# PEER stage of a hybrid transformer layer: the query projections of heads 2 to 7 move from ahead of the expert stream into it

## The reference, cut to the part that the change touches

Per token, eight heads choose 16 of 16,384 experts each by product keys; each chosen expert contributes one dot product with its row of `u`, a Gelu, a gate weight, and its row of `v`.

## Time and profile before

| what | value |
|---|---|
| time, median of 3 runs | 971.76 us (971.53 to 1024.8) |
| span of the profiled execution, slowest core | 972.8 us |
| span of the eight cores | 951.0 to 972.8 us |
| TensorE busy | 799.3 us (82%) |
| VectorE busy | 572.5 us (59%) |
| ScalarE busy | 301.8 us (31%) |
| GpSimd busy | 199.6 us (21%) |
| gathers, DMA queue 0 | 136.34 MB, 42.8% of 16 engines' span |
| mean DMA rate of the span | 216 GB/s |

### The profile page before, as it was taken

How to read it: one execution, slowest core, us unless ns; L and a number is a source line. 1 busy time by engine, 2 the same in 40 slices (tenths; PEclk the granted TensorE clock), 3 DMA queues, 4 the chain that set the end, 5 groups by cost and what they waited for, 6 DMA issues and landing times. The chain is left out here.

```text
span 972.8 us, 10144 instructions; the slowest of 8 cores (951.0 to 972.8 us)
## 1 busy us (share of the span) xinstructions
PE 799.3 (82%) x3084; PEld 516.5 (53%) x3084; DVE 572.5 (59%) x997; ACT 301.8 (31%) x497; POOL 199.6 (21%) x176
## 2 busy tenths in 40 slices
PE   7998999999999989899885768667776656666686
PEld 5767788888888747557675523222232222222234
DVE  4576666675765646758847354637666656544343
ACT  5334422322313145787411212121222111111123
POOL 6524100000000000000003023343434323333320
PEclk8999999999999999999988878878779879898799
DMA  8402201101100769947989499999999999999990
GB/s 226 148 22 87 87 22 44 44 23 44 44 1 1 255 224 304 310 190 260 328 307 314 155 313 326 327 325 319 332 323 337 314 326 322 319 332 318 311 335 23
DMA packets 29542, 210.17 MB, mean 216 GB/s; under 512 B 4240, under 2 KB 4592, under 8 KB 9648
## 3 DMA queue, kind: packets, MB, share of 16 engines
q0 software_dynamic: 19264, 136.34, 42.8%
q1 hardware_dynamic: 10224, 73.18, 22.3%
HBM read 208.96 MB, written 0.54 MB: 215 GB/s over the span
## 5 line engine op out<-in xcount | busy, mean ns | idle before, releaser
L1678 PE MATMUL peer_expert_acc<-peer_rows,peer_diagonal 128*128 128x512 f32 x512 | 277.8, 704 | 125.3 <-ACT peer_diagonal L1743 122.7
L1620 POOL DMA_INDIRECT peer_rows<-in_peer_uv,peer_expert x128 | 147.6, 1153 | 689.6 <-DVE peer_expert L1826 411.2
L1678 PEld LDWEIGHTS peer_expert_acc<-peer_rows,peer_diagonal 128*128 128x128 f32 x512 | 113.4, 228 | 289.0 <-issue 289.0
L1841 DVE SCALAR_TENSOR_TENSOR peer_rows<-peer_rows,peer_h 128x1024 f32<-128x1024 f32 x128 | 154.7, 1225 | 129.0 <-DMA peer_rows<-in_peer_uv,peer_expert 127.0
L360 PE MATMUL banks<-split_input,prefix_w_hi 128*128 128x512 f32 x320 | 91.0, 406 | 6.7 <-DVE split_input L702 5.3
L360 PE MATMUL prefix_odd_banks<-split_input,prefix_w_hi 128*128 128x512 f32 x320 | 90.7, 405 | 0.0
L1738 ACT ACTIVATE peer_hidden<-peer_hidden 128x4 f32<-128x4 f32 (+1 forms) x38 | 7.8, 205 | 242.9 <-DVE peer_rows L1841 242.8
L751 DVE SCALAR_TENSOR_TENSOR prefix_conv<-prefix_padded,prefix_taps,prefix_conv 128x1024 f32<-128x1024 f32 x60 | 77.1, 1285 | 6.5 <-DVE prefix_padded_c L731 0.4
L360 PEld LDWEIGHTS banks<-split_input,prefix_w_hi 128*128 128x128 f32 x320 | 60.1, 190 | 24.1 <-issue 10.3
L360 PEld LDWEIGHTS prefix_odd_banks<-split_input,prefix_w_hi 128*128 128x128 f32 x320 | 59.9, 188 | 16.9 <-issue 3.3
L360 PE MATMUL banks<-split_input,prefix_w_lo 128*128 128x512 f32 x160 | 50.9, 399 | 0.0
(11 more groups left out here) (330 smaller groups left out, 1061.5 us busy)
## 6 DMA issues: line engine op xcount, KB each, us to landing
stream<-in_w_stream SPq DMA_DIRECT2D x25, 2048.0 KB, 12.9
prefix_w_raw<-in_w_xbc SPq DMA_DIRECT2D x24, 512.0 KB, 3.3
prefix_staging<-in_x_t SPq DMA_DIRECT2D x8, 512.0 KB, 7.8
peer_rows<-in_peer_uv,peer_expert POOLq DMA_INDIRECT x128, 11.7
prefix_b_nat<-scratch_rel_row POOLq DMA_DIRECT2D x1, 1536.0 KB, 9.4
experts_keys<-in_peer_keys SPq DMA_DIRECT2D x1, 1024.0 KB, 9.5
halo_h<-in_w_ple SPq DMA_DIRECT2D x1, 1024.0 KB, 12.5
experts_gain_row<-in_ffn_gain_row SPq DMA_DIRECT2D x1, 512.0 KB, 10.7
```

Of the source, the lines that this page charges most:

```text
L1620: pool.indirect_dma_start(rows[:, r, :], None, a["peer_uv"], bass.IndirectOffsetOnAxis(ap=expert[:, slot:slot + 1], axis=0)).then_inc(gath ...
L1678: mm = pe.matmul(expert_acc[:, half, :], diagonal[:, slot % DIAGONALS, :], rows[:, slot % RING, D + half * HALF:D + (half + 1) * HALF], st ...
L1841: dve.scalar_tensor_tensor(out=u, in0=u, scalar=1.0, in1=h[:], op0=ALU.mult, op1=ALU.mult, accum_out=hidden[:, slot:slot + 1]).then_inc(do ...
```

```diff
-        PIECES = {8 + n: divmod(n, 4) for n in range(8)}
+        AHEAD = 2
+
+        PIECES = {(PEER_HEADS - AHEAD) * TOP // QUAD - 2 + n: divmod(n, 4) for n in range(8)}
...
             pe.wait_ge(experts.arrived, experts.all)
-            for head in range(PEER_HEADS):
+            for head in range(AHEAD):
                 queries(head)
                 scores(head)
             for slot in range(SLOTS):
+                head, at = divmod(slot, TOP)
+                if at == 0 and head + AHEAD < PEER_HEADS:
+                    queries(head + AHEAD)
+                    scores(head + AHEAD)
                 if slot == TOP:
                     embed()
...
-            for head in range(PEER_HEADS):
+            def keep_scores(head):
                 act.wait_ge(queried, head + 1)
                 if head >= 2:
                     act.wait_ge(scored, head - 1)
...
                 act.activation(score[:, head, :, :], score_acc[:, head % 2, :, :], ACT.Copy,
                                scale=root[:, 0:1]).then_inc(score_kept, 1)
+
+            for head in range(AHEAD):
+                keep_scores(head)
             for n, slots in enumerate(ROUNDS):
                 first, end = slots[0], slots[-1] + 1
+                if first % TOP == 0 and first // TOP + AHEAD < PEER_HEADS:
+                    keep_scores(first // TOP + AHEAD)
                 if first == 2 * TOP:
...
-                if head + 2 < PEER_HEADS and at // QUAD < len(ROUTE):
+                if head + AHEAD < PEER_HEADS and at // QUAD < len(ROUTE):
...
-                    ROUTE[at // QUAD](head + 2)
+                    ROUTE[at // QUAD](head + AHEAD)
```

## The result

The changed kernel takes 981.61 us (median of 4 runs, 978.41 to 985.6), the kernel before beside it 973.66 us. The ratio is 1.0087, 95% interval 1.0044 to 1.013. In some executions the cores of one half of the chip show a lower granted clock and the time is longer whatever the kernel (1024.8 us in one of the four of before); ratios and intervals leave these out.

What follows compares the result with a forecast made beforehand. The prediction took the gathers to bound the kernel, so only idle DMA time counts: about 10 us gained at the stage's start, about 13 us lost where heads begin, so 975 us, range 962 to 987.

Steps and rivals of the forecast that it cites:

- That gathers bound the stage, and only idle DMA time can be won or lost: Where the change acts, 600 to 700 us: DMA engines 99% busy at 325 GB/s, every compute engine with idle time.
- About 10 us gained by the earlier start: Start of the stage: first round about 16 us earlier, near 535.5; about 3 of 13 us idle DMA time stay.
- the 13 us taken to be there before: Idle DMA time at the stage's start: 36% of 540 to 550 us and 94% of 550 to 560.
- About 13 us lost at the heads' starts: Slots 16, 32, 48, 64, 80: DMA dry 3 to 4 us each; second gate chunk fills the first, four count.
- The delay of the round: Where heads begin: query and score matmuls, two copies, then Exp and Gelu table loads delay the round about 6 us.
- the reserve: At head 2's start: four gathers in flight, worth about 12.5 us of DMA from 653.1; next issued at about 666.5.
- The sum: Whole kernel: -10 + 13, so 975 us, within 2%; chance of within 2% 0.89.
- The way to a gain: Strongest other side: all 13 us won, gathers in flight cover delays, about 959 us; faster by over 2% given 0.02.

## Why the prediction was right in its outcome and off in its sizes

**Main cause.** The change loses where heads begin. Queries, two copies, scores, an Exp and two ScalarE table loads follow one another there, and the head's first round waits for all of them: over the eight cores 9.8 to 10.7 us between the matmuls of two rounds, where it was 4.5 to 5.2. The gathers in flight don't last that long, and idle DMA time in the later stream (from 25 us after the first expert matmul on) rises from 4.5 to 22.2 us a core. With the Exp and the two table loads put ahead of the copies the gap is 1.5 to 3.3 us shorter at these five heads' starts (13.8 us in all, and 3.8 more at the starts of heads 6 and 7), idle time falls to 7.0 us, and the ratio to the kernel before falls from 1.0087 (1.0044 to 1.013) to 0.9936 (0.9893 to 0.9978). That is 1.5%, or 14.7 us. With the query matmuls done twice (3.7 us more at five heads, 18.5 in all) the ratio is 1.0282 (1.0253 to 1.0311), 19 us more. By the intervals both differences are known to within 5 to 6 us, so near the changed kernel's operating point a microsecond of delay at a head's start costs about a microsecond of the kernel. With the queries of two heads only left in the stream the ratio is 0.9993 (0.996 to 1.0026). A short delay is nearly free: after the reordering the gaps are still 1.7 to 3.1 us longer than before the change, and idle time in the later stream is only 2.5 us above before.

**That gathers bound the stage, and only idle DMA time can be won or lost: right.** TensorE's added matmuls weren't made up, though it has a third of the stage free. Moving the split of the gate's weight to later rounds was timed alone at 1.0014 (0.9985 to 1.0043).

**About 10 us gained by the earlier start: too much.** The first expert matmul was to come 41 us after the stage's first query matmul, and came after 39.2. About 3 us of idle DMA time were to stay there, and 3.7 stayed. What was off is the 13 us taken to be there before, read from one core. On it, and on one other, ScalarE had stood for 10.6 us in the middle of the query copies, and the first expert matmul came at 57.1 us; on the other six it came at 46.5 to 49.2. Over all cores the start moved by 10.6 us, and idle DMA time there fell from 8.1 to 3.7 us: 4.4 us gained.

**About 13 us lost at the heads' starts: right in kind, too little at head 2.** The delay of the round was forecast at 6 us and is 5.2 on average, 6.0 at head 2. The DMA engines were to run dry for 3 to 4 us at heads 2 to 5, and at head 1 the second chunk of the gate's weight was to fill the time. Measured as a mean of the cores, idle time around the start is 0.2 us at head 1, 7.1 at head 2 and 3.5, 3.4 and 3.2 at heads 3 to 5. The term that was mis-sized is the reserve: the four gathers in flight were taken to be worth 12.5 us from the end of the round's fourth dot product. At head 2 the last byte moved 8.2 to 10.9 us after it, 9.7 on average: of the 4.26 MB of four gathers only 3.2 MB were still to come, at 332 GB/s, much as forecast. The next gather was issued 13.2 us after that dot product there, as forecast (13.4), so the spell was longer. The embedding copy, 1.0 us on ScalarE, which stands in the chain at head 2 alone, wasn't counted either. At heads 3 to 5 the 3 to 4 us came out partly by luck: on the cores that ran dry there the reserve was short too (9.1 to 11.6 us), but the next gather came sooner than forecast (11.1 to 12.9 us after the dot product), and the cores that got it after 7.3 to 9.7 us never stood quite still. In all, idle time in the later stream rose by 22.2 - 4.5 = 17.7 us instead of 13.

**The sum.** Idle time rises by 17.7 - 4.4 = 13.3 us a core, forecast were 3. The time rose by less, 0.87% or 8.5 us. The gathers' packets took less time, 402.2 us a core on average instead of 412.0, which would make up the difference; but two profiles of the kernel with only the split of the gate's weight moved differ by 7.8 us in the same figure (414.0 and 406.2), so this isn't shown. The forecast of 975 us with a range of 962 to 987 holds the 981.61 us, and within 2% it stays; two terms were off by about 5 us each in the same direction. The stage's mean rose by 4.5 us from the profile of before to that of after; the same two profiles of one kernel differ by 6.9 us in it (446.2 and 439.3 us), so that the timed ratio decides on the size.

**The way to a gain** (all of the idle start won, the delays covered by the gathers in flight, 959 us) wasn't taken by the change itself: the delays weren't covered. With ScalarE's loads out of the way they nearly are, and the kernel gains 0.64%. That is less than the 1.3% of the forecast, since the start holds less.

What stays open: how the rest of the delay splits between TensorE's queries and the two copies. Only the queries' doubling, their number in the stream and the tables were tried.

## What to carry to other kernels

Work interleaved into a stream that is limited by transfers is free only as long as its longest run of dependent steps is shorter than what is left of the transfers in flight (here 2 to 3 us a head were nearly free, and 5 were not); add up the whole chain on every engine that runs in order, and put table loads and anything that is ready early ahead of the wait, not behind it. Read gains and losses from all cores and from every place where they arise, not from one core or one place: a core may be the slowest because of something that the change doesn't touch, and one head may lose twice what the others do.

## What was not expected of the hardware

In the changed kernel one core moves bytes faster while the other of the two shown here is dry. Windows of cores 6 and 7 of the changed kernel, 10 us apart in phase (their stages start at 505.2 and 494.8 us); each core's times count from its own start:

Core 6:

```profile
720.00:730.00 10.00, 10.00 (x24) 4.28 (x23) 8.35 (x21) 1.48 (x5) 6.53 (x6) 1.00 0.63 189
770.00:780.00 10.00, 8.11 (x12) 3.48 (x13) 8.00 (x29) 2.46 (x8) 2.00 (x2) 0.66 0.49 156
```

Core 7:

```profile
650.00:660.00 10.00, 10.00 (x20) 4.31 (x19) 8.70 (x26) 1.59 (x5) 3.69 (x4) 0.78 0.39 121
660.00:670.00 10.00, 5.65 (x14) 2.19 (x12) 5.08 (x9) 0.20 (x1) 4.98 (x5) 0.90 0.99 414
720.00:730.00 10.00, 6.67 (x9) 2.84 (x10) 7.79 (x18) 1.48 (x5) 1.56 (x1) 0.52 1.02 417
770.00:780.00 10.00, 4.77 (x6) 2.19 (x7) 6.82 (x17) 1.48 (x5) 0.29 (x2) 0.52 0.99 383
```

While core 6 is partly dry (108 GB/s from 660 to 670 us, shown with the result, 189 and 156), core 7 moves 414, 417 and 383 GB/s; while core 7 stands at 121 (650 to 660 us), core 6 moves 305 in 74% of the time. In the kernel before, a core moved 325 GB/s with its DMA engines 99% busy. So the share of busy DMA time doesn't tell how fast bytes move. That one core's dry spell is partly given to its neighbour, and that it empties the neighbour's reserve sooner, fits these windows but isn't shown: no run kept one of the two cores idle, and the windows are matched on the assumption that both cores start together. The Trainium skill (HBM Reference, Specifications) says that the two cores of a pair share one memory stack, and gives about 425 GB/s for a core that streams alone and about 358 with both streaming; the 414 and 417 lie just under the first, though the other core still moved 108 and 189, and the 325 lies below the second.

The wait of 10.6 us on ScalarE, between the query copies of heads 2 and 3, is on two of eight cores in the profile of before. It comes back, with 9.3 to 10.8 us, on two of eight cores in each of the three other profiles of kernels that make seven or eight heads' scores ahead of the stream, and on none in the three that make three heads' scores there. The trace puts it down to another core or an unknown queue. What it is wasn't tried.

A switch of ScalarE's table took 1.28 us in all: the load at 655.34 begins as the copy before it ends (654.30 + 1.01), and the Exp starts at 656.63. In the same way each of the 54 table loads on each core is followed by its instruction within 0.02 us. The Trainium skill (ScalarE: Activation LUTs, What ACT_TABLE_LOAD costs) gives the same load and a drain of 1.38 us on top; no such drain is to be seen here.
